# Layer norms that TensorE scales while it turns them: diagonal roots, a shorter root chain, x finished by GpSimd

**Trace summary.** The page is one execution under the profiler, slowest core; times in us unless marked ns, Lnnn a source line. Parts: engine busy times, 40 slices in busy tenths (PEclk is TensorE's granted clock), DMA queues, the critical chain, the costliest instruction groups (busy, mean ns, idle before and its releaser), DMA issues.

```text
span 1351.5 us, 19646 instructions
## 1 busy us (share of the span) xinstructions
PE 1307.1 (97%) x7440; PEld 1134.4 (84%) x7440; DVE 952.3 (70%) x1262; ACT 730.5 (54%) x1000; POOL 152.3 (11%) x144
## 2 busy tenths in 40 slices
PE   8999999699999999999999999999999999999995
PEld 7888887587888888888898888888889988888884
DVE  6666666869666676666676767666678778777877
ACT  6444456775444465444566765444447443556662
POOL 2200002468100000000022310000003110000000
PEclk9999999799999999999999999999999999999998
DMA  8755644055655546655543356555533343456550
GB/s 286 220 187 191 198 146 148 32 167 178 214 193 188 186 156 213 191 186 186 187 156 125 126 172 218 186 188 190 182 124 105 115 156 125 156 187 204 199 186 31
DMA packets 165425, 229.25 MB, mean 170 GB/s; under 512 B 4027, under 2 KB 135354, under 8 KB 165248
## 3 DMA queue, kind: packets, MB, share of 16 engines
q1 hardware_dynamic: 163120, 221.33, 50.4%
q0 software_dynamic: 2160, 7.24, 1.9%
q10 hardware_dynamic: 96, 0.02, 0.0%
HBM read 227.53 MB, written 1.05 MB: 169 GB/s over the span
## 4 chain that ended last, share of the span: by engine, by line
PE 85%; DVE 9%; ACT 3%; issue 2%; POOL 0%; DMA 0%; SPq 0%; DVEq 0%; ACTq 0%
PE ps L430 27%; PE ps L437 14%; PE ps L376 13%; PE ps L377 12%; PE ps L378 12%; DVE w_lo L306 3%; ACT w_hi L298 1%; PE ps L675 1%; PE ps L1379 1%; PE ps L2205 1%; PE ps L1342 1%; PE ps L775 0%; PE ps L543 0%; PE ps L1346 0%; PE ps L1344 0%
## 5 line engine op out<-in xcount | busy, mean ns | idle before, releaser
L306 DVE TENSOR_TENSOR w_lo<-raw,w_hi 128x2048 fp32r<-128x2048 f32 x208 | 485.8, 2337 | 99.4 <-ACT w_hi L298 99.1
L430 PE MATMUL ps<-h_both,w_hi 128*128 128x512 f32 x1744 | 418.4, 391 | 2.1 <-DVE s_sb L904 1.4
L298 ACT ACTIVATE w_hi<-raw 128x2048 fp32r<-128x2048 f32 x208 | 396.5, 1907 | 21.0 <-PE ps L378 20.7
L430 PEld LDWEIGHTS ps<-h_both,w_hi 128*128 128x128 f32 x1744 | 323.1, 188 | 67.7 <-DVE s_sb L904 1.8
L437 PEld LDWEIGHTS ps<-h_both,w_lo 128*128 128x128 f32 x1744 | 224.6, 191 | 8.9
L437 PE MATMUL ps<-h_both,w_lo 128*128 128x256 f32 x1744 | 228.1, 283 | 0.0
L898 ACT ACTIVATE s_sb<-ps 128x512 f32<-128x512 f32 x88 | 52.5, 597 | 231.1 <-PE ps L437 231.0
L376 PE MATMUL ps<-w_hi,gu_hi 128*128 128x512 f32 x400 | 156.4, 391 | 1.0 <-DVE w_lo L306 1.0
L377 PE MATMUL ps<-w_hi,gu_lo 128*128 128x512 f32 x400 | 156.2, 391 | 0.0
L378 PE MATMUL ps<-w_lo,gu_hi 128*128 128x512 f32 x400 | 155.6, 389 | 0.0
L904 DVE TENSOR_TENSOR s_sb<-ps,s_sb 128x512 f32<-128x512 f32 x88 | 60.7, 690 | 103.0 <-ACT s_sb L898 103.0
(11 more groups left out here) (341 smaller groups left out, 1677.4 us busy)
## 6 DMA issues: line engine op xcount, KB each, us to landing
raw<-in_ffn_w_up_dram SPq DMA_DIRECT2D x44, 1024.0 KB, 5.3
raw<-in_ffn_w_down_dram SPq DMA_DIRECT2D x44, 1024.0 KB, 4.9
raw<-in_ffn_w_gate_dram SPq DMA_DIRECT2D x43, 1024.0 KB, 5.4
raw<-in_w_up_dram SPq DMA_DIRECT2D x22, 1024.0 KB, 5.1
raw<-in_w_in_dram SPq DMA_DIRECT2D x14, 1024.0 KB, 5.4
raw<-in_odd_w_qkv_dram SPq DMA_DIRECT2D x12, 1024.0 KB, 5.1
raw<-in_w_down_dram SPq DMA_DIRECT2D x11, 1024.0 KB, 5.0
raw<-in_even_w_in_dram SPq DMA_DIRECT2D x4, 1024.0 KB, 5.2
```

What stands on the lines that cost most here:

```text
L298: act.activation(w_hi[slot][:, :], raw[slot][:, :], ACT.Copy).then_inc(w_hi_ready, 1)
L306: dve.tensor_tensor(w_lo[slot][:, :], raw[slot][:, :], w_hi[slot][:, :].bitcast(F32), ALU.subtract).then_inc(w_lo_ready, 1)
L430: pe.matmul(PS[:, bank, :], a[:, k, t * P:(t + 1) * P], h_both[:, :, k, :], start=k == 0, stop=False, skip_group_check=True)
```

**Starting point.**

| what | value |
|---|---|
| median of 3 runs | 1355.24 us (1351.64 to 1356.18) |
| the profiled execution, its own time | 1353.35 us |
| its span | 1351.5 us |
| granted TensorE clock over the span | 0.992 of full |
| busy share: PE, PEld, DVE, ACT, POOL | 97%, 84%, 70%, 54%, 11% |
| HBM traffic | 169 GB/s over the span |

**Reference program.**

```python
def _layer_norm(x, g, b):
    mu = jnp.mean(xf, axis=-1, keepdims=True)
    var = jnp.mean(jnp.square(xf - mu), axis=-1, keepdims=True)
    y = (xf - mu) * lax.rsqrt(var + LN_EPS)
    return (y * g.astype(jnp.float32) + b.astype(jnp.float32)).astype(x.dtype)
...
    x = _layer_norm(x, ln_emb_g, ln_emb_b)
...
        x = _layer_norm(DEEPNORM_ALPHA * x + mix, ln_mix_g[l], ln_mix_b[l])
...
        x = _layer_norm(DEEPNORM_ALPHA * x + ffn, ln_ffn_g[l], ln_ffn_b[l])
```

**Modification.** Roots: `rsqrt` takes eight operations in place of ten, one step of third order and one Newton step, and can issue other work of VectorE (`beside`) between an operation and the wait for it. Embedding and mix norm (`RootNorm`): VectorE centers and applies the gain (two quarters beside the roots, the other two later), then writes two diagonal matrices 128 x 128 with the roots on the diagonal (`ln_diag`); in place of a transpose TensorE multiplies the centered block by the diagonal, and adds the bias by a second product with the identity into the same place, so eight products for each quarter, all of plain float32, where four transposes stood. `X` itself, which later layers need, is finished by GpSimd, two operations for each of four quarters, once the last low part of the norm is written. Two waits are new for it: VectorE waits for it ahead of the next addition to `X` (much later in both cases), and GpSimd's loads of the last norm's gain and bias wait behind it. Last norm: the four centerings go beside the roots. Statistics of the embedding norm: GpSimd multiplies three of four quarters by the RMS gain (`pool_weigh`), and VectorE takes the statistics of a quarter one quarter later and waits for it. `norm_fill` falls from 38 to 24 and from 24 to 19; the `weight_fill` calls stay.

```diff
+CUBIC = 0.375 ** 0.5
...
+    ln_diag = nc.alloc_sbuf_tensor_at("ln_diag", [P, TB, P], F32, offset=place["fox_k_lo"] + 4 * S)
...
-        def link(eng, ins):
+        def link(eng, ins, beside=()):
             count[0] += 1
             ins.then_inc(step, 1)
+            for work in beside:
+                work()
             eng.wait_ge(step, count[0])
...
-    def rsqrt(dve, x, n, out=None, done=None):
+    def rsqrt(dve, x, n, out=None, done=None, beside=()):
+        work = iter(beside)
+        def step(ins):
+            dlink(dve, ins, itertools.islice(work, 1))
         y, t, u = nt[:, 0, 0:n], nt[:, 1, 0:n], nt[:, 2, 0:n]
-        dlink(dve, dve.tensor_scalar(y.bitcast(I32), x.bitcast(I32), -0.5, RSQRT_MAGIC, ALU.mult, ALU.add))
-        for step in range(3):
-            dlink(dve, dve.tensor_tensor(t, y, y, ALU.mult))
-            dlink(dve, dve.scalar_tensor_tensor(u, t, -0.5, x, ALU.mult, ALU.mult))
-            o = y if step < 2 else x if out is None else out
-            m = dve.scalar_tensor_tensor(o, u, 1.5, y, ALU.add, ALU.mult)
-            if step == 2 and done is not None:
-                m.then_inc(done, 1)
-            else:
-                dlink(dve, m)
+        step(dve.tensor_scalar(y.bitcast(I32), x.bitcast(I32), -0.5, RSQRT_MAGIC, ALU.mult, ALU.add))
+        step(dve.tensor_tensor(t, y, y, ALU.mult))
+        step(dve.scalar_tensor_tensor(u, t, CUBIC, x, ALU.mult, ALU.mult))
+        step(dve.scalar_tensor_tensor(t, u, -1.25 / CUBIC, u, ALU.add, ALU.mult))
+        step(dve.scalar_tensor_tensor(y, t, 1.875, y, ALU.add, ALU.mult))
+        step(dve.tensor_tensor(t, y, y, ALU.mult))
+        step(dve.scalar_tensor_tensor(u, t, -0.5, x, ALU.mult, ALU.mult))
+        m = dve.scalar_tensor_tensor(x if out is None else out, u, 1.5, y, ALU.add, ALU.mult)
+        if done is not None:
+            m.then_inc(done, 1)
+        else:
+            step(m)
...
+    class RootNorm(Norm):
+        rooted = sem("norm_rooted")
+        finished = sem("norm_finished")
+        def __init__(self, at, nth, second_unit, b, banks=(0, 1, 2, 3)):
+            Norm.__init__(self, at, second_unit, X, banks)
+            self.nth, self.b = nth, b
+        def pe_turn(self, pe, q):
+            tb, half = QUARTERS[q]
+            pe.wait_ge(self.normed, self.at * 4 + q + 1)
+            pe.wait_ge(self.rooted, TB * self.nth + TB)
+            for k in range(4):
+                f = slice((4 * half + k) * P, (4 * half + k + 1) * P)
+                o = PS[:, self.banks[q], k * P:(k + 1) * P]
+                pe.matmul(o, X[:, tb, f], ln_diag[:, tb, :], start=k == 0, stop=False, skip_group_check=True)
+                m = pe.matmul(o, self.b[:, f], ident, start=False, stop=True, skip_group_check=True)
+            m.then_inc(self.turned, 1)
+        def center(self, dve, src, g, q):
+            tb, half = QUARTERS[q]
+            f = slice(half * 512, (half + 1) * 512)
+            dve.scalar_tensor_tensor(X[:, tb, f], src[:, tb, f], mv[:, tb, 0:1], g[:, f], ALU.subtract, ALU.mult)\
+               .then_inc(self.normed, 1)
+        def dve_roots(self, dve):
+            for tb in range(TB):
+                dve.tensor_scalar(ln_diag[:, tb, :], ident, ss[:, tb:tb + 1], None, ALU.mult).then_inc(self.rooted, 1)
+        def pool_finish(self, pool):
+            pool.wait_ge(self.lo, self.at * 4 + 4)
+            for tb, half in QUARTERS:
+                f = slice(half * 512, (half + 1) * 512)
+                x = X[:, tb, f]
+                plink(pool, pool.tensor_scalar(x, x, ss[:, tb:tb + 1], None, ALU.mult))
+                m = pool.tensor_tensor(x, x, self.b[:, f], ALU.add)
+            m.then_inc(self.finished, 1)
+        def wait_finished(self, eng):
+            eng.wait_ge(self.finished, self.nth + 1)
...
+            if ready is not None:
+                ready.wait_finished(dve)
...
-    def layer_norm(dve, at, g, b, rows_in, done, norm=None):
-
+    def moments(dve, at):
         dve.wait_ge(stats_done, 4 * (at + 1))
         for tb in range(TB):
             m = dve.bn_aggr(mv[:, tb, :], bn[:, tb, :, :].rearrange("p a b -> p (a b)"))
         dlink(dve, m)
         dlink(dve, dve.tensor_scalar(ss[:, 0:2], mv[:, :, 1], EPS_LN, None, ALU.add))
-        rsqrt(dve, ss[:, 0:2], 2)
+    def layer_norm(dve, at, g, rows_in, norm):
         dve.wait_ge(rows_in, 32)
-        for tb, half in QUARTERS:
+        moments(dve, at)
+        rsqrt(dve, ss[:, 0:2], 2, beside=[lambda q=q: norm.center(dve, X, g, q) for q in range(2)])
+        norm.dve_roots(dve)
+        for half in range(2):
+            norm.dve(dve, half=half, beside=(lambda q: norm.center(dve, X, g, 2 + q)) if half == 0 else None)
+    def last_norm(dve, at, g, b, rows_in, centered, done):
+        dve.wait_ge(rows_in, 32)
+        def center(q):
+            tb, half = QUARTERS[q]
+            f = slice(half * 512, (half + 1) * 512)
+            dve.scalar_tensor_tensor(X[:, tb, f], X[:, tb, f], mv[:, tb, 0:1], g[:, f], ALU.subtract, ALU.mult)\
+               .then_inc(centered, 1)
+        moments(dve, at)
+        rsqrt(dve, ss[:, 0:2], 2, beside=[lambda q=q: center(q) for q in range(4)])
+        for q, (tb, half) in enumerate(QUARTERS):
             f = slice(half * 512, (half + 1) * 512)
             x = X[:, tb, f]
-            dlink(dve, dve.scalar_tensor_tensor(x, x, mv[:, tb, 0:1], g[:, f], ALU.subtract, ALU.mult))
+            dve.wait_ge(centered, q + 1)
             dve.scalar_tensor_tensor(x, x, ss[:, tb:tb + 1], b[:, f], ALU.mult, ALU.add).then_inc(done, 1)
-            if norm is not None and tb == 1:
-                norm.dve(dve, half=half)
...
-            def stats(q, tb, half):
+            def stats(q):
+                tb, half = QUARTERS[q]
+                if q < 3:
+                    dve.wait_ge(self.weighed, q + 1)
+                dve.bn_stats(bn[:, tb, half, :], XN[:, tb, half * 512:(half + 1) * 512]).then_inc(stats_done, 1)
+            def after(q, tb, half):
+                if q < 3:
+                    if q:
+                        stats(q - 1)
+                    return
                 f = slice(half * 512, (half + 1) * 512)
-                if q == 0:
-                    dve.wait_ge(rows_in, 48)
-                dve.wait_ge(final_x, q + 1)
+                dve.wait_ge(rows_in, 48)
+                dve.wait_ge(final_x, 4)
                 dlink(dve, dve.tensor_tensor(XN[:, tb, f], X[:, tb, f], g_norm[:, f], ALU.mult))
-                dve.bn_stats(bn[:, tb, half, :], XN[:, tb, f]).then_inc(stats_done, 1)
-            return stats
-
-        def dve(self, dve, g, b, done, norm):
+                stats(3)
+                stats(2)
+            return after
+        def pool_weigh(self, pool, g_norm, rows_in):
+            pool.wait_ge(rows_in, 48)
+            for q in range(3):
+                tb, half = QUARTERS[q]
+                f = slice(half * 512, (half + 1) * 512)
+                pool.wait_ge(final_x, q + 1)
+                pool.tensor_tensor(XN[:, tb, f], X[:, tb, f], g_norm[:, f], ALU.mult).then_inc(self.weighed, 1)
+        def dve(self, dve, g, norm):
             dve.wait_ge(stats_done, 4)
             for tb in range(TB):
                 m = dve.bn_aggr(mv[:, tb, :], bn[:, tb, :, :].rearrange("p a b -> p (a b)"))
@@ -1923,14 +2022,10 @@
             dve.wait_ge(self.square, 4)
             dlink(dve, dve.scalar_tensor_tensor(ss[:, 0:2], ss[:, 0:2], EPS_RMS, ss[:, 2:4], ALU.add, ALU.add))
             dlink(dve, dve.scalar_tensor_tensor(ss[:, 0:2], ss[:, 0:2], EPS_LN, mv[:, :, 1], ALU.mult, ALU.add))
-            rsqrt(dve, ss[:, 0:2], 2)
-            for tb, half in QUARTERS:
-                f = slice(half * 512, (half + 1) * 512)
-                x = X[:, tb, f]
-                dlink(dve, dve.scalar_tensor_tensor(x, XN[:, tb, f], mv[:, tb, 0:1], g[:, f], ALU.subtract, ALU.mult))
-                dve.scalar_tensor_tensor(x, x, ss[:, tb:tb + 1], b[:, f], ALU.mult, ALU.add).then_inc(done, 1)
-                if tb == 1:
-                    norm.dve(dve, half=half)
+            rsqrt(dve, ss[:, 0:2], 2, beside=[lambda q=q: norm.center(dve, XN, g, q) for q in range(2)])
+            norm.dve_roots(dve)
+            for half in range(2):
+                norm.dve(dve, half=half, beside=(lambda q: norm.center(dve, XN, g, 2 + q)) if half == 0 else None)
...
+        final_norms.pool_weigh(pool, rowvec[:, 0, :], vec_in)
+        n_emb.pool_finish(pool)
         rec.pool(pool)
...
         pool.wait_ge(n_conv.normed, 3 * 4)
+        n_conv.pool_finish(pool)
+        pool.wait_ge(n_conv.finished, 2)
...
             elif what == "rec_proj":
+                if n == 2:
+                    n_emb.wait_finished(dve)
                 rec_proj.dve(dve, n, stats_of(dve, mixed_x))
...
-        layer_norm(dve, 1, rowvec[:, 0, :], rowvec[:, 1, :], vec2_in, n_conv.normed, n_conv)
-        conv_ffn.dve(dve, stats_of(dve, conv_x))
-        layer_norm(dve, 2, rowvec[:, 0, :], rowvec[:, 1, :], vec3_in, out_x)
```

(30 more changed lines are left out.)

**Forecast.** TensorE was taken to bound the kernel (85% of the span), with the norms' turns in series; 8.8 + 0 + 1.7 + 3.0 + 1.0 - 1.0 - 0.4 = +13.1 us gave 1367.4 us, range 1358 to 1376.

**Outcome.** Run time went up by 1.1%.

The changed kernel takes 1370.2 us (median of 4, 1370.0 to 1374.0) against 1355.5 for the kernel before on the same chip: ratio 1.011, 95% interval 1.0093 to 1.0127, so 14.7 us slower. Forecast was 1367.4 in a range of 1358 to 1376. The profiled executions differ by 16.7 us (spans 1368.2 and 1351.5), the sum in the prediction by 13.1.

A forecast was written before the change was run, and what follows sets the result against it.

The forecast's parts named there:

- The turns, the largest term: Embedding and mix norm: eight float32 products take 1.79 us a turn, in series on the chain; +4.4 us a norm, 8.8 in all.
- Rival 1: Both inner norms: turns cost what transposes cost today, 0.42 us, so no change, 1356.4 us; chance 0.07.
- Roots and first turn: Inner norms: eight root operations with two centerings between; TensorE starts at R + 3.1, today R + 3.55; gain 0.45 us.
- Statistics: Embedding norm: GpSimd weighs three quarters while VectorE takes statistics; 0 us, between -1.45 and +0.9.
- The clock: Embedding norm: fewer fills leave TensorE a 3.1 us pause and half clock behind it, +1.7 us (0 to 3.4); mix norm none.
- GpSimd's finishing: Behind both inner norms: GpSimd's finishing of x contends with VectorE; mix norm +3.0 us (0 to 8), embedding norm +1.0 (0 to 3).
- the three feed-forward microseconds: Two feed-forward starts in the earlier trace, 25.32 us with GpSimd at work and 22.16 without: 3.16 us, used to size contention.
- rival 2: Behind the norms: GpSimd blocks VectorE for most of its 11 us, TensorE waiting too; +8 and +2, 1373.4 us; chance 0.11.
- Rival 3: Behind the norms: GpSimd works only in VectorE's gaps and TensorE's clock holds; 1361.7 us; chance 0.10.
- rival 4: Whole kernel: only VectorE's shorter path counts, turns and contention hidden; near 1348 us; chance 0.04.
- The last norm: Last norm: centerings beside shorter roots gain 1.2 us, stores may queue; -1.0 us, between -0.5 and -1.2.
- Roots elsewhere: Nine other root calls lose two operations each, most beside TensorE's work; -0.4 us, between 0 and -1.5.

The follow-up runs named there:

- fitted fills: Changed kernel with 33 and 19 useless products ahead of the first turns in place of 24 and 19; ratio 1.0080 to the kernel before.
- no finish: Changed kernel without GpSimd's finishing of x in both norms, x left centered and unscaled; ratio 1.0037 to the kernel before.
- one-source finish: Changed kernel with GpSimd's two-input addition on each quarter replaced by a second one-input scaling; ratio 1.0056 to the kernel before, median 1362.1 us.
- late finish: Changed kernel with GpSimd's finishing of x behind the mix norm put off until the feed-forward's fifth of eleven steps; ratio 1.0072 to the kernel before.

**Why the prediction was right, and what was mis-sized.**

**The turns, the largest term, right.** Two passes of 0.112 a product, 1.79 a turn: measured 1.79. +4.4 a norm was forecast, measured +4.9 in the mix norm and, with the clock's part taken off, 16.22 - 11.38 = +4.8 in the embedding norm. The 0.4 between them are 0.2 of a later first turn and 0.2 to 0.3 at the start of the first unit, which the sum took too short. Rival 1, turns at the price of transposes, fell with the first turn; without the bias product it would have been half as bad, not gone.

**Roots and first turn.** Two centerings went between the roots, and the first turn began 991.20 - 987.94 = 3.26 behind the first root operation, forecast 3.1.

**Statistics.** Forecast 0, measured -0.7: inside its bounds. GpSimd began to weigh 1.83 us behind the first addition (981.12 - 979.29); the forecast had 2.4 (981.0, with the addition at 978.62).

**The clock, right in the embedding norm, missed in the feed-forward.** Forecast +1.7, measured 1.6 by the fitted fills; the pause was 2.37 us, not 3.1, and the first 0.9 us behind it ran at full clock. The step that failed is that the clock's term was put at nothing behind the mix norm: "a pause under 1 us, no price" held for the turn there (1.04 us), but I priced VectorE's lateness behind the norm without asking what TensorE does while it waits. It paused 4.80 us before the first down product (0.51 in the kernel before) and ran the next ones at half clock, another 1.6. The stretch in the windows, with PEclk as seventh number:

```profile
1193.50:1197.00 3.50, 3.46 (x9) 2.78 (x9) 2.07 (x5) 2.97 (x4) 0.00 (x0) 0.52 0.52 202
```

The Trainium skill, TensorE: Matmul & The Clock Gate, Part 1, says that an idle array is gated to half rate; by that rule the pause at 1193.54 had to be priced too, and the trace agrees (4.80 us of pause, a clock of 0.52 behind it).

**GpSimd's finishing.** Mix norm forecast +3.0 (0 to 8), measured +4.3, with the clock 5.9; embedding norm +1.0, measured +1.1. The mechanism was right, its size too small: the three feed-forward microseconds of the earlier trace rows were taken from another pattern, one split held up by GpSimd's two-input row and a second one, at 316.73, by a long one-input operation (last section), while here four additions of 1.3 us each met four operations of VectorE on the chain. The finishing cost 7.0 us by the rows of no finish, halfway between the forecast's 4 and the 10 of rival 2. Rival 2 had the right engines in the way, TensorE's wait among them, but too much of it, since the eight scalings of the one-source finish cost 0.9 behind the mix norm. The Trainium skill, SBUF — State Buffer, Terms, says that the port pair of the two engines is held for a whole instruction. The additions agree (a split that waited 1.1 us for the rest of one); the one-source finish limits it, as there a split took 2.28 beside the end of GpSimd's scaling. Rival 3, GpSimd in VectorE's gaps and the clock held, and rival 4, turns and contention hidden, fall with the same rows.

**The last norm.** Forecast -1.0, measured -1.3. The stores now follow 0.66 apart and land 2.1 us behind their issue, 2.0 in the kernel before, so the queueing that was allowed for didn't come:

```profile
1362.94 2.74 DVE L1968 SCALAR_TENSOR_TENSOR x_tok<-x_tok,ss,rowvec 128x512 f32<-128x512 f32 x4
1363.72 2.32 SPq L2642 DMA_DIRECT2D out_dram<-x_tok  x4
```

Four issues over 2.32 us against 4.68.

**Roots elsewhere.** Forecast -0.4; the profiled executions show +0.7 up to the first addition of block one's last feed-forward. The eleven kernels with the same program up to there have it between 978.50 and 980.33, so nothing can be read from that. In the recurrence the roots gave 0.4 (42.98 to 42.60), and the roots alone gave 3.1 us with an interval from 1.2 to 4.9, the inner norms' part among them. This term may have been sized too small.

**The number.** The spans differ by 16.7 where the sum said 13.1; the medians differ by 14.7. That 1367.4 came within 2.8 of 1370.2 is in part luck: the rows fell 3.6 short (1.6 of clock and 1.3 of finishing above all), and the medians, in which the kernel before stands 2.2 above its profiled execution, hid 2.0 of it. The range, too, was narrower than its terms: its low end, 1358, kept the turns at their full 8.8, though their own bound went down to today's price (rival 1, 1356.4).

**What to carry to other kernels.**

Moving work from VectorE to TensorE or GpSimd pays only if the receiving engine isn't the path there: a float32 product is two passes here, 0.224 us for 128x128x128, and a GpSimd addition with two inputs in SBUF held VectorE's two-input operations up to its end. A short one-input operation cost VectorE far less, but a long one held it up as well, so look at what VectorE asks for behind GpSimd's start, or do the one VectorE operation (0.67 us) that two of GpSimd's (1.7 and 1.3) replaced. When a change makes one engine late, look at how long TensorE then idles, and count the half clock that follows; and when it makes one early, cut the fills to fit, since fills that overrun are on the path. The parts of this change that only shorten VectorE's own chain (roots, centerings beside them, last norm) are worth 0.2 to 0.4% by themselves: 0.9976 of the kernel before as they stand, 0.9959 with fewer and fitted fills.

**What the runs showed of the hardware.**

**GpSimd's one-input operations.** The kernel before has one of 1752 columns (L2598) beside a split, in its third feed-forward; GpSimd first, then VectorE:

```profile
316.40 4.90 POOL L2598 TENSOR_SCALAR rowvec<-rowvec 128x1752 f32<-128x1752 f32 x1 [5.62 <-DMA rowvec<-in_c_rel_bias_dram]
```

```profile
316.73 5.48 DVE L306 TENSOR_TENSOR w_lo<-raw,w_hi 128x2048 fp32r<-128x2048 f32 x1
```

The split took 5.48 in place of 2.29. It ended at 322.21, so by its usual length it got going at 319.9, while GpSimd's operation ended at 321.30. In the changed kernel the same operation of GpSimd waited for the split and then held the product of the gate (L1069):

```profile
317.29 6.73 POOL L2695 TENSOR_SCALAR rowvec<-rowvec 128x1752 f32<-128x1752 f32 x1 [5.62 <-DMA rowvec<-in_c_rel_bias_dram]
```

```profile
320.16 3.16 DVE L1069 TENSOR_TENSOR p_sb<-s_sb 128x512 f32<-128x512 f32 x1
```

3.16 in place of 0.69. So a one-input operation of GpSimd also holds VectorE's two-input ones up, by these rows for the first part of its length and not to its end (GpSimd's recorded ends are rough). With 512 columns it cost 0.1 to 0.4 us. No run varies the length, so where the part ends isn't shown.

**A pause and the clock.** The same pause can end either way. In the recurrence TensorE pauses for 1.8 us in the profile of every one of the fourteen kernels. The changed kernel and the one with fitted fills:

```profile
1109.63 0.47 PE L379 MATMUL ps<-w_hi,h_both 128*128 128x512 f32 x1 [1.83 <-DVE arena L1316]
```

```profile
1107.20 0.77 PE L379 MATMUL ps<-w_hi,h_both 128*128 128x512 f32 x1 [1.82 <-DVE arena L1316]
```

The one goes on at full clock, the other at half clock for some products, and a profile with it is 1.5 to 2.7 us longer in this stretch. Four of the fourteen kept full clock, the kernel before, the changed one, the late finish and the one without bias products; in the ten others a granted clock of 0.50 came at once or within 2 us. Elsewhere in these stretches pauses of 0.3 to 1.4 us were followed by full clock, those of 2.37, 3.24 and 4.80 by half clock, as that of 2.96 in the earlier trace rows. Two single profiles can thus differ by 2 us for a reason that is not in the edit, and a gain of that size has to be read from its own stretch, or from many runs.
